# A two-layer encoder on one core: the first attention's value and output blocks move to other units

### Which function is being tuned?

```python
def neighborhood_attention(h, w_qkv, rpb, w_o):
    qkv = (h @ w_qkv).reshape(B, rows, GRID_W, 3, NA_HEADS, NA_HEAD_DIM)
    ...
    s = jnp.einsum('bqhd,biqjhd->bhqij', q_r, k_nb).astype(jnp.float32)
    s = s + bias.astype(jnp.float32)[None]
    p = jax.nn.softmax(s.reshape(B, NA_HEADS, GRID_W, kh * WIN_W), axis=-1)
    ...
    o = jnp.einsum('bhqij,biqjhd->bqhd', p, v_nb)
    ...
    return o @ w_o

# layer 0, then layer 1 with grouped-query attention and a top-2-of-8 expert SwiGLU
a = rmsnorm(h, norm_g[i, 0])
a = neighborhood_attention(a, na_w_qkv[j], na_rpb[j], na_w_o[j])
h = h + rmsnorm(a, norm_g[i, 1])
f = rmsnorm(h, norm_g[i, 2])
f = swiglu(f, ffn_w_gate[j], ffn_w_up[j], ffn_w_down[j])
h = h + rmsnorm(f, norm_g[i, 3])
```

### Which lines change?

For the first attention alone: the two blocks of the values' second tile move from units 2 and 3 to 3 and 5, and ScalarE's copy of their result from unit 3 to unit 5 and ahead of the copy of the turned probabilities. The split of piece O0+2 moves from unit 4 (ScalarE) and 5 (VectorE) to unit 7 on both. The last block of the output's first half, for tile 1 and column 1, moves from behind the attention to unit 9, ahead of that unit's own values.

```diff
             def beside_first(u):
                 if u == 0:
                     split_until(O0 + 1)
                 if u == 3:
-                    keep_second_values(1)
                     split_until(O0 + 2)
-                if u == 4:
+                if u == 7:
                     split_until(O0 + 3)
+
+            def beside_first_turn(u):
+
+                if u in (1, 5):
+                    keep_second_values(u // 4)
...
-            attention(0, beside_first, lambda u: keep_second_values(0) if u == 1 else None)
+            attention(0, beside_first, beside_first_turn)
...
-            attention(0, [O0, O0 + 1, O0 + 1, O0 + 1, O0 + 2] + [O0 + 3] * 6)
+            attention(0, [O0] + [O0 + 1] * 3 + [O0 + 2] * 3 + [O0 + 3] * 4)
...
-                if u in (2, 3):
+                if u in (3, 5):
                     pe.wait_ge(values_kept, 1)
-                    token_blocks(n + u - 2, u - 2, 1, 7).then_inc(piece_used, 1)
+                    token_blocks(n + u // 4, u // 4, 1, 7).then_inc(piece_used, 1)
...
                 if u == 8:
                     pe.wait_ge(s["biased"], 8)
                     output_part(O0, 0, 1, 0).then_inc(piece_used, 1)
+                if u == 9:
+                    output_part(O0, 0, 1, 1).then_inc(piece_used, 1)
...
-            output_part(O0, 0, 1, 1).then_inc(piece_used, 1)
```

### What did one profiled run look like?

One profiled execution on the slowest core, in us unless ns is written; L12 is line 12 of the kernel. 1 busy time (PEld: TensorE's weight loads), 2 busy tenths in 40 slices (PEclk: granted clock), 3 DMA queues, 4 the chain that ended last, 5 costly groups with the idle time before them and its releaser, 6 DMA issues.

```text
span 1581.6 us, 20022 instructions
## 1 busy us (share of the span) xinstructions
PE 1543.8 (98%) x7472; PEld 1276.5 (81%) x7473; DVE 1174.3 (74%) x899; ACT 983.6 (62%) x842; POOL 120.5 (8%) x81
## 2 busy tenths in 40 slices
PE   7989999999999999999999999999999999999997
PEld 7867888887777887888888888888888888888885
DVE  4865554446968985544446888888888888888888
ACT  4475433335766775433435777777777777777775
POOL 2600000000003201000001001001001001001001
PEclk9999999999999999999999999999999999999999
DMA  9924655555326997655556999999999999999993
GB/s 331 293 96 133 214 181 192 186 186 177 116 81 239 398 389 269 213 186 187 187 192 232 384 378 371 382 375 368 382 370 376 376 377 369 379 377 368 375 378 132
DMA packets 222056, 442.75 MB, mean 280 GB/s; under 512 B 10569, under 2 KB 10729, under 8 KB 222001
## 3 DMA queue, kind: packets, MB, share of 16 engines
q1 hardware_dynamic: 214752, 428.44, 75.8%
q0 software_dynamic: 7248, 13.52, 2.8%
HBM read 443.15 MB, written 10.53 MB: 287 GB/s over the span
## 4 chain that ended last, share of the span: by engine, by line
PE 91%; DVE 6%; ACT 1%; issue 1%; DMA 0%; DVEq 0%; SPq 0%; ACTq 0%
PE ps L1313 28%; PE ps L1317 28%; PE ps L1314 27%; DVE w_lo L874 1%; PE ps L1753 1%; PE ps L1486 1%; PE ps L1488 1%; PE ps L1487 1%; PE ps L1441 1%; PE ps L1408 1%; PE ps L1421 1%; PE ps L1680 0%; DVE sc L1025 0%; DMA cst<-in_consts 0%; ACT w_hi L545 0%
## 5 line engine op out<-in xcount | busy, mean ns | idle before, releaser
L874 DVE TENSOR_TENSOR w_lo<-raw,w_hi 128x2048 fp32r<-128x2048 f32 x406 | 946.3, 2343 | 276.9 <-ACT w_hi L545 276.7
L545 ACT ACTIVATE w_hi<-raw 128x2048 fp32r<-128x2048 f32 x406 | 777.4, 1916 | 279.5 <-PE ps L1317 266.7
L1313 PE MATMUL ps<-w_hi,act_hi 128*128 128x512 f32 x1376 | 542.8, 394 | 4.1 <-ACT w_hi L545 3.3
L1314 PE MATMUL ps<-w_hi,act_lo 128*128 128x512 f32 x1376 | 536.7, 390 | 0.0
L1317 PE MATMUL ps<-w_lo,act_hi 128*128 128x512 f32 x1376 | 369.4, 390 | 0.2 <-DVE w_lo L874 0.2
L1313 PEld LDWEIGHTS ps<-w_hi,act_hi 128*128 128x128 f32 x1376 | 258.7, 188 | 59.8 <-ACT w_hi L545 3.7
L1317 PEld LDWEIGHTS ps<-w_lo,act_hi 128*128 128x128 f32 x1376 | 258.7, 188 | 55.3 <-DVE w_lo L874 0.9
L1314 PEld LDWEIGHTS ps<-w_hi,act_lo 128*128 128x128 f32 x1376 | 258.7, 188 | 52.1
L1313 PE MATMUL ps<-w_hi,hT_hi 128*128 128x512 f32 x616 | 242.3, 393 | 0.0
L1314 PE MATMUL ps<-w_hi,hT_lo 128*128 128x512 f32 x616 | 240.0, 390 | 0.0
L1317 PE MATMUL ps<-w_lo,hT_hi 128*128 128x512 f32 x616 | 164.9, 390 | 0.0
(11 more groups left out here) (188 smaller groups left out, 880.1 us busy)
## 6 DMA issues: line engine op xcount, KB each, us to landing
raw<-in_moe_w_gate SPq DMA_DIRECT2D x112, 1024.0 KB, 7.5
raw<-in_moe_w_up SPq DMA_DIRECT2D x112, 1024.0 KB, 7.7
raw<-in_moe_w_down SPq DMA_DIRECT2D x112, 1024.0 KB, 6.9
raw<-in_ffn_w_gate SPq DMA_DIRECT2D x14, 1024.0 KB, 5.1
raw<-in_ffn_w_up SPq DMA_DIRECT2D x14, 1024.0 KB, 5.0
raw<-in_ffn_w_down SPq DMA_DIRECT2D x14, 1024.0 KB, 4.9
raw<-in_na_w_qkv SPq DMA_DIRECT2D x12, 1024.0 KB, 14.2
raw<-in_gqa_w_qkv SPq DMA_DIRECT2D x6, 1024.0 KB, 5.0
```

Source lines behind the costliest of these rows:

```text
L545: act.activation(w_hi[:, n % SPLIT], raw[:, n % RAW], ACT.Copy).then_inc(hi_ready, 1)
L874: dve.tensor_tensor(w_lo[:, n % SPLIT], raw[:, n % RAW], w_hi[:, n % SPLIT].bitcast(F32), ALU.subtract).then_inc(lo_ready, 1)
L1313: pe.matmul(out, hi(b), wh, start=start and b == 0, stop=False)
L1314: pe.matmul(out, lo(b), wh, start=False, stop=False)
```

### How long did it take before?

| what | before |
|---|---|
| median of three runs | 1584.45 us (1583.61 to 1590.07) |
| the profiled execution's own time | 1583.45 us |
| its span in the trace | 1581.6 us |
| TensorE busy over the span | 98% |
| share of the chain that ended last: TensorE, VectorE | 91%, 6% |
| stretch 78 to 124 us (the attention's units): TensorE, VectorE, ScalarE busy | 40.56, 29.00, 30.93 us of 46 |
| granted TensorE clock in that stretch, and from 124 to 140 us | 0.96, 1.00 of full speed |
| one split: ScalarE part, VectorE part | 1.91, 2.29 us |
| one block of an output piece in the attention, from its first matmul to the start of what follows (118.94 to 121.88) | 2.94 us |
| scaling of a unit's probabilities on VectorE (four instructions) | 1.14 us |
| exponentials of a unit on ScalarE (113.67 to the copy at 115.64) | 1.97 us |

### Did it help?

Run time stayed within half a per cent, up by 0.39%.

| what | before | after |
|---|---|---|
| median | 1584.42 us (19 runs, 1581.59 to 1590.07) | 1591.69 us (19 runs, 1588.04 to 1593.76) |
| ratio to before, 95% interval | | 1.0039 (1.0032 to 1.0046) |
| span of the profiled execution | 1581.6 us | 1588.3 us |

The account below looks back on a forecast made before the run. TensorE was taken as the bound: 2.5 us gained early, some 4 us of wait, 1.03 us filled, leaving +0.5; through the norms' chain about 2.7 us reach the end. Forecast 1586.8 us, range 1582.0 to 1591.0.

Parts of the forecast that it names:

- TensorE's path sets the end: Whole kernel: TensorE bounds it, so only its idle time in the first attention and the norms behind it can move.
- The new wait of some 4 us in unit 8: Unit 8, ahead of the last unit's turn: TensorE idles some 4 us behind ScalarE's copy, both split halves and the scaling.
- The early gain: Units 4 to 6: idle 2.79 us and most of a halved-clock turn go, unit 2 idles some 2 us; net 2.5 us earlier.
- The last unit's turn near 119.7 us: Unit 8: this turn comes at about 119.7 us instead of 118.09, so the early gain becomes a loss of 1.6 us.
- The moved block fills 1.03 us: Ahead of the last values: the moved output block fills 1.03 us of TensorE's idle time, which leaves +0.5 us.
- the norms' chain passes on about 2.2 us: First norm: ScalarE's later split of O0+3 delays the chain TensorE awaits; about 2.7 us reach the end, 0.5 included.

### Why the kernel became slower, and where the prediction was right or wrong

**The main cause** is the place of one split on VectorE. The change puts VectorE's low part of piece O0+2 into unit 7, ahead of the scaling of the last unit's probabilities, and ScalarE makes the high part in the same unit only behind its copy of the turned probabilities. So VectorE idles 4.25 us at the waiting split, the last 2.7 us of them with the exponentials done, splits for 2.29 us, and only then scales; TensorE idles 3.93 us ahead of the last unit's turn, where it had no wait before. With VectorE's split moved to unit 8 and all else of the change kept, the kernel took 1585.01 us against 1584.95 us of before (31 runs taken with it), ratio 0.9999 (0.9990 to 1.0008), where the change had 1.0039; the stretch from the attention's first scores to the first norm's turn became 5.46 us shorter. With the splits moved alone in the kernel before, the ratio was 1.0029 (1.0018 to 1.0040), with the same wait (3.94 us) ahead of the same turn.

The 5.46 us are two things. The way from unit 6's turn (the one in that unit's step) to the last unit's is 4.01 us longer (13.62 against 9.61 us). What follows, up to the turn of the first norm, is 1.43 us longer (24.38 against 22.95 us), because TensorE comes out of the wait at the lower of its clocks: eight transposes took 1.97 us in place of 1.09 us, and from 122.6 to 126.0 us the granted clock was 0.54, which is mostly the level of 1.2 GHz, against 1.00, the level of 2.4 GHz, in the same stretch with the split in unit 8. The Trainium skill, in "TensorE: Matmul & The Clock Gate", section "What's actually happening", says that the clock gate follows how busy TensorE has lately been; this trace agrees, with 0.75 us of busy time from 118.0 to 122.6 us ahead of the drop.

That VectorE does not pass a waiting split is seen in those last 2.7 us of idle time, in which the scaling behind the split had its input ready. The Trainium skill, in "PSUM — Partial Sum Buffer", section "Engine vs sequencer instructions", calls the queues of ScalarE, VectorE and GpSimd strictly first in, first out; the trace agrees.

**The other parts** are small. The last output block inside the attention, alone in the kernel before, cost 1.12 us by the trace (ratio 1.0007, 0.9998 to 1.0017): it fills 1.03 us of idle time, but the last values end later, and with them ScalarE's split of the next piece, its table load and the norms' chain, for which TensorE then waits 2.16 us in place of 0.29. The moved value blocks, with ScalarE's split moved but VectorE's in unit 8, brought 0.38 us by the trace (1585.47 us, ratio 0.9996, 0.9982 to 1.0011, no change that the times can show); the value blocks were not moved alone, so their own share of the 0.38 us is not shown. The three add up: 5.46 + 1.12 - 0.38 = 6.20 us. They must, as each is the difference of two neighbouring kernels in one row of changes; that the block's 1.12 us came out the same in the kernel before and beside the other moves is a check of its own.

Point by point:

- *TensorE's path sets the end, and only the idle time in the attention and the norms behind it can move.* Right. Behind the first norm's turn nothing was lost: the distance between the two traces went from 7.16 us there to 6.73 us at 1447 us, and 0.96 us of it stood ahead of the change.
- *The new wait of some 4 us in unit 8, by the copy, both halves of the split and the scaling in a row.* Right: 3.93 us, in that order.
- *The early gain: unit 6's turn 2.5 us earlier.* This is the step that failed. It came 0.37 us earlier (35.18 against 35.55 us behind the first scores). The idle time in unit 5 and the lower clock behind it did go, 4.4 us in all. What the sum lacked is what came back: unit 2, from which a block was taken, gave back the 2 us of idle time foreseen (2.07 us), but behind them values and scores ran at the lower clock, 1.97 and 1.84 us in place of 1.09 and 1.13 us, which is 1.6 us more, and unit 6 had 1.04 us of idle time in place of 0.58 us. These make nearly all of the 2.1 us. Nor does the forecast's 2.5 us come out of the terms it gave: 2.79 us and most of 0.88 us for the slow turn, less 2 us, are at most 1.7 us. It is reached only with the slow values behind that turn (1.83 us in place of 1.09 us), which also went but were not named. A second mistake cost nothing in the sum: the 2.79 us of unit 5 were put down in part to the split of piece O0+2. With the splits moved alone they stayed 2.79 us, since it was O0+1's split that stood ahead of that scaling; by the traces it was the value block now in unit 5 that filled them. That the 2.79 us went is so in part luck.
- *The last unit's turn near 119.7 us, a loss of 1.6 us.* Too small by what the early gain lacked. It came at 122.68 us, 3.63 us later than before once the 0.96 us of the start are taken off.
- *The clock behind the new wait.* Not counted in the prediction, though the kernel before had shown it, with a turn of 1.97 us behind 2.79 us of idle time. It cost 1.43 us.
- *The moved block fills 1.03 us and the norms' chain passes on about 2.2 us.* Right: the 1.03 us are filled, TensorE's wait ahead of the first norm's turn grew from 0.29 to 2.16 us, and TensorE itself took some 0.3 us more; the block alone gave +1.12 us, where 1.1 us behind the last unit's turn were forecast.

So the direction and the main wait were right and the size was not: 2.7 us of trace were forecast, 6.20 came. The 2.1 us of missing early gain and the 1.4 us of low clock are the difference. In both, the lower clock behind a new wait of TensorE was left out: 1.6 and 1.4 us, 3.0 us of the 3.5. (The forecast time was also put only 2.35 us above the median of before, 0.35 us less than its own sum.) The forecast was 1586.8 us with a range to 1591.0 us; the median of 1591.69 us lies 0.7 us above that range, and before times the ratio, 1590.6 us, just within it. That it stays within 0.5% was right.

### What carries over to other kernels?

Work that is put beside a chain has to be placed on every engine's own program order: ask at each wait of it what stands behind it on the same engine. When two engines share a job (here the high part and the low part), ask whether the second one's half can stand a step behind the first one's, and behind whatever the critical engine needs next; here that one move was worth 5.46 us in the trace. And an idle time is explained only by what stands ahead of its releaser on that engine: a block that fills a gap in one unit opens one in the unit that it left, which costs more than its length if the clock falls there.

### What did the runs show of the hardware that was not expected?

The three kernels with a gap of 2.07 us in unit 2 all show a lower granted clock behind it, in this flow of scores, short transposes and values: 0.66, 0.66 and 0.69 from 87 to 92 us, where the kernel before had 1.00. Gaps of 1.03 and 1.04 us had nothing slow behind them in any of these traces. A wait of some 2.2 us ahead of the norm's turn went both ways. The clock fell in the kernel with VectorE's split in unit 8 (2.15 us; 0.79 from 139 to 144 us) and in the one with the last block inside alone (2.16 us; 0.88 from 139 to 144 us), but not in the changed kernel (2.17 us; 1.00 from 144 to 150 us). So the length of a gap alone did not decide it; what else did stays open.
